# A hybrid decoder step: x joins the down projection in sixteen pieces, with new orders at four places

### What does this kernel compute?

```python
def rmsnorm(x, g):
    y = x * lax.rsqrt(jnp.mean(jnp.square(x), -1, keepdims=True) + EPS)
    return y * g

def mixer_inputs(x, ...):
    proj = rmsnorm(x, norm1_g) @ w_in        # 2048 x 6480: queries, keys, values, gates
...
def finish(x, attn_o, ret_o, gr, w_out, norm2_g, w_up, w_down, final_norm_g):
    rn = ret_o * lax.rsqrt(jnp.mean(jnp.square(ret_o), -1, keepdims=True) + EPS)
    rg = rn.reshape(b, n, RET_HEADS * RET_DV) * jax.nn.silu(gr)
    mixed = jnp.concatenate([attn_o, rg], -1) @ w_out
    x = x + mixed
    u = rmsnorm(x, norm2_g) @ w_up           # 2048 x 8192
    x = x + jnp.square(jax.nn.relu(u)) @ w_down   # 8192 x 2048
    return rmsnorm(x, final_norm_g)
```

### What does the change do?

- x_prompt is loaded in two halves of its columns. Twelve of its sixteen groups of transposes run ahead of the first tile, the other four inside it, and the squares of the second halves come later on ScalarE.
- In the first group up, the last eighth of the products of slots 0 to 3 is held back by up to two slots. The last two squares move to ScalarE, and the inverse root of the second norm is found for tokens on partitions and spread by TensorE.
- The first chunk of the down projection writes its sums to `xr` and does not add. x is loaded one tile at a time into `rb`, in the sixteen groups after that chunk, and VectorE adds one tile in each (`add_mixed`), between `take_a(g, 0)` and the low part of slot 5 (`S_W3`).
- In the last chunk, half of the rows are scaled by ScalarE (`scaled_by_gain`).

```diff
-            def load_x(q):
-                sp.dma_start(xr[:, 4 * q:4 * q + 4, :], x2_dram[:, 4 * q:4 * q + 4, :]).then_inc(s_acc[q], 16)
+            def load_x(f):
+                sp.wait_ge(s_xadd, X_ADDED0 + f)
+                sp.dma_start(rb[:, :], x2_dram[:, f, :]).then_inc(s_acc, 16)
...
             for g in range(GROUPS):
-                if UP_GROUPS <= g < GROUPS - 1:
+                if g == UP_GROUPS:
+                    load_hidden(0, 5)
+                    load_hidden(0, 6)
+                    load_block(g + 1, "21")
                     load_block(g + 1, "11")
-                if g + 2 < GROUPS:
+                elif UP_GROUPS < g < GROUPS - 1:
+                    load_block(g + 1, "11")
+                if g != UP_GROUPS and g + 2 < GROUPS:
                     load_block(g + 2, "22")
...
-                if g == UP_GROUPS:
-                    sp.wait_ge(s_used, done(SLOTS * UP_GROUPS - 1))
-                    load_x(0)
-                    load_hidden(0, 5)
-                    load_hidden(0, 6)
-                if UP_GROUPS <= g < GROUPS - 2:
+                if UP_GROUPS < g < GROUPS - 2:
                     load_block(g + 2, "21")
...
                 if UP_GROUPS <= g < GROUPS - 1:
                     load_block(g + 1, "12")
+                if g == UP_GROUPS:
+                    load_block(g + 2, "22")
+                    load_block(g + 2, "21")
                 if g >= UP_GROUPS:
                     c, gg = divmod(g - UP_GROUPS, DOWN_GROUPS)
-                    if c == 0 and gg < 3:
-                        load_x(gg + 1)
+                    if 1 <= c <= KT // DOWN_GROUPS:
+                        load_x(g - UP_GROUPS - DOWN_GROUPS)
...
+                    if g == 0 and s < 4:
+                        if s == 2:
+                            pe.wait_ge(s_evac, TILE_OUT + KT)
+                        product(g, s, Z[:, bank, 0:HT], hi, lo, 8, True, ready=split[s], ks=range(7))
+                        for t in ((), (), (0, 1), (2, 3))[s]:
+                            hi, lo = tokens_of(t)
+                            product(g, t, Z[:, (x, x + 1, a, x)[t], 0:HT], hi, lo, 8, False, ready=split[t], ks=(7,)
+                                    ).then_inc(s_used, 1)
+                        continue
...
+            def scaled_by_gain(f):
+
+                act.wait_ge(s_td, taken_dve(TAIL_GROUP + f // 4, "XY"))
+                if f >= 4:
+                    act.wait_ge(s_yx, f - 3)
+                act_fn(yt[:, f % 4, :], xr[:, f, :], ACT.Identity, scale=gf[:, f:f + 1]).then_inc(s_yta, 1)
...
+            def add_mixed(f):
+
+
+                dve.wait_ge(s_acc, 16 * (f + 2))
+                dve.wait_ge(s_td, taken_dve(UP_GROUPS + DOWN_GROUPS + f, "A1"))
+                v.tensor_tensor(xr[:, f, :], xr[:, f, :], rb[:, :], ALU.add).then_inc(s_xadd, 1)
+                dve.wait_ge(s_xadd, X_ADDED0 + f + 1)
...
                 if not is_up(g):
                     take_a(g, 0)
+                if UP_GROUPS + DOWN_GROUPS <= g < UP_GROUPS + DOWN_GROUPS + KT:
+                    add_mixed(g - UP_GROUPS - DOWN_GROUPS)
                 low_sum(g, S_W3)
```

More of the change, by code:

```diff
@@ L250, in build @@
         wsum_s = at("wsum_s", 5 * PIECE + 4160, [P, 1024])
-        u1 = at("u1", 2 * PIECE, [P, T])
-        nv = at("nv", 2 * PIECE + 2080, [P, T])
-        ny = at("ny", 2 * PIECE + 4160, [P, T])
+        ndiag = at("ndiag", 2 * PIECE, [P, 5, P])
         ident, cmask = const[:, 0:P], const[:, P:2 * P]
@@ L345, in weight_sum, with turned @@
             return wsum_p
+        def turned(f):
+            b = 4 if f == KT - 2 else 6
+            return Z[:, b, :].rearrange("p (k d) -> p k d", d=P), Z[0:NS, b + 1, 0:P]
         def flat(x):
@@ L353, in build @@
         s_evac = sem("tile_taken")
-        s_x = [sem(f"x_loaded_{u}") for u in range(5)]
+        s_xs = sem("samples_loaded")
+        s_xh = [[sem(f"x_loaded_{u}") for u in range(QB)], [sem(f"x_half_then_x_again_{u}") for u in range(QB)]]
         (s_cst, s_rot, s_gr, s_lng, s_pt, s_set, s_ssq, s_gt, s_gc, s_xt, s_xr, s_a0h, s_a0, s_spill, s_var, s_sqrt,
@@ L384, in build @@
         s_kept = [sem(f"x_kept_{u}") for u in range(2)]
-        s_acc = [sem(f"x_again_{u}") for u in range(4)]
+        s_acc, s_xadd = s_xh[1][0], s_xh[1][1]
+        X_ADDED0 = 16
         s_seg = [[sem(f"hidden_loaded_{c}_{s}") for s in range(SLOTS)] for c in range(2)]
-        (s_hx, s_th4, s_ths, s_tl4, s_h2, s_t3, s_t2s, s_bh, s_bld, s_blp, s_ld, s_sum, s_ta, s_td, s_rel, s_sqh,
+        (s_hx, s_th4, s_ths, s_tl4, s_h2, s_t3, s_t2s, s_bh, s_bld, s_yta, s_ld, s_sum, s_ta, s_td, s_rel, s_sqh,
          s_comb, s_hch, s_hcl, s_hid, s_sqf, s_ssq2, s_p7a, s_scl, s_s22, s_sqx, s_end) = (
@@ L390, in build @@
                 "h2_scaled", "t4_t1_hi", "t4_t1_summed", "t4_t1_lo", "h2_kept", "t3_ready", "t2_summed", "blocks_hi",
-                "blocks_lo", "blocks_lo_pool", "weights_lo_vector", "weights_summed", "taken_scalar", "taken_vector",
+                "blocks_lo", "y_scaled_scalar", "weights_lo_vector", "weights_summed", "taken_scalar", "taken_vector",
                 "hidden_rectified", "hidden_squared", "hidden_summed", "hidden_hi", "hidden_lo", "hidden_stored",
@@ L412, in _ @@
             sp.dma_start(const[:, :], shapes_const).then_inc(s_cst, 16)
[L413 to L417, removed]
+            sp.dma_start(xs_in[:, :], x_sample.rearrange("b o d -> (b o) d")).then_inc(s_xs, 16)
+            for half in range(2):
+                cols = slice(half * D // 2, (half + 1) * D // 2)
+                for tb in range(QB):
+                    if half == 0 and tb == QB - 1:
+                        load_unit(0, 0, rows(w_in, 0, OFF_KA))
+                    sp.dma_start(x_in[:, tb, cols], x_prompt[0, tb * P:(tb + 1) * P, cols]).then_inc(s_xh[half][tb], 16)
             load_unit(1, 1, rows(w_in, 1, OFF_KA))
@@ L565, in _ @@
                         sp.dma_start(hid_dram[g - 1, :, :, part, :], x[:, :, :].bitcast(F32)).then_inc(s_hid, 16)
-                if g < UP_GROUPS:
+                if g < UP_GROUPS - 1:
                     load_block(g + 2, "21")
@@ L683, in _ @@
             pe.wait_ge(s_cst, 16)
-            pe.wait_ge(s_x[4], 16)
+            pe.wait_ge(s_xs, 16)
             for f in range(KT):
@@ L689, in _, with turn_x, x_split_and_turns @@
             turn(G[:, 1, 0:48], graw[:, :], 48).then_inc(s_gt, 1)
-            for tb in range(QB):
[L691 to L699, removed]
+            def turn_x(half, tb):
+                pe.wait_ge(s_xh[half][tb], 16)
+                for q in range(2 * half, 2 * half + 2):
+                    e = 8 * half + 2 * tb + q % 2
+                    if e >= 4:
+                        pe.wait_ge(s_xr, e - 2)
+                    for r in range(4):
+                        last = turn(B[:, e % 4, r * P:(r + 1) * P], x_in[:, tb, (4 * q + r) * P:(4 * q + r + 1) * P], P)
+                    last.then_inc(s_xt, 1)
+            for tb in range(QB):
+                turn_x(0, tb)
+            turn_x(1, 0)
+            turn_x(1, 1)
+            def x_split_and_turns(k):
+                if k in (1, 2):
+                    turn_x(1, k + 1)
+                x_split(k)
+            tile(0, 0, 0, 0, ready=x_split_and_turns)
             def spread_rms():
@@ L731, in qi_tile @@
                 tile(TILE_QI + t, TILE_QI + t, unit_of(TILE_QI + t), unit_of(TILE_QI + t), **kw)
-            tile(1, 1, 2, 2, KIWI, between=spread_rms)
+            tile(1, 1, 2, 2, KIWI, ready=lambda k: spread_rms() if k == 11 else None)
             qi_tile(0, between=lambda: turn_tokens(kt, P, 0, 2))
@@ L928, in spread_squares, with spread_rms2, product @@
                 pe.wait_ge(s_n2, KT + 1)
-                for half in range(2):
-                    last = mm(Z[:, half, 0:HT], ones[:, :], ssum[:, half * HT:(half + 1) * HT])
+                for tb in range(5):
+                    tok = slice(tb * P, min(tb * P + P, T))
+                    last = mm(Z[0:tok.stop - tok.start, 0, tb:tb + 1], ssum[:, tok], ones[:, 0:1])
                 last.then_inc(s_n2m, 1)
-            def product(g, s, out, moving_hi, moving_lo, per, start, ready=None, half=0, of=1):
+            def spread_rms2():
+                pe.wait_ge(s_n2v, 1)
+                pe.wait_ge(s_diag, 2)
+                for tb in range(QB):
+                    mm(Z[:, 0, tb * P:(tb + 1) * P], ones[:, :], ndiag[:, tb, :])
+                mm(Z[:, 1, 0:NS], ones[0:NS, :], ndiag[0:NS, 4, 0:NS]).then_inc(s_rbm, 1)
+            def product(g, s, out, moving_hi, moving_lo, per, start, ready=None, half=0, of=1, ks=None):
                 slot = ring(SLOTS * g + s)
-                for k in range(per):
+                for k in ks or range(per):
                     if ready:
@@ L965, in pair_split, with block_split @@
                 pe.wait_ge(s_tl4, k + 1)
-            def block_split(n):
+            def block_split(first, last):
                 def ready(k):
                     if k in (0, 7):
```

(197 more changed lines are left out.)

### What does the profiler show before the change?

How to read it: one execution, slowest core, us unless ns; L and a number is a source line. 1 busy time by engine, 2 the same in 40 slices (tenths; PEclk the granted TensorE clock), 3 DMA queues, 4 the chain that set the end, 5 groups by cost and what they waited for, 6 DMA issues and landing times.

```text
span 2361.5 us, 45904 instructions
## 1 busy us (share of the span) xinstructions
PE 2299.5 (97%) x18402; PEld 2240.2 (95%) x18402; DVE 1500.5 (64%) x2064; ACT 1012.6 (43%) x1270; POOL 961.4 (41%) x402
## 2 busy tenths in 40 slices
PE   8999999999999999989999999999899999999996
PEld 7978899999999899979999999999899999999996
DVE  5258725555555554677777777777666666666676
ACT  5141222222232423456666666666444333444344
POOL 3422323333333443434444444444344444444442
PEclk9999999999999999989999999999999999999998
DMA  6522313333323354346666676776876656665622
GB/s 224 132 81 81 107 52 87 89 92 92 90 77 84 105 173 139 104 131 193 198 193 194 194 203 197 199 203 203 289 270 216 193 194 198 216 195 193 198 72 82
DMA packets 468303, 367.85 MB, mean 156 GB/s; under 512 B 17890, under 2 KB 435874, under 8 KB 466722
## 3 DMA queue, kind: packets, MB, share of 16 engines
q1 hardware_dynamic: 456082, 351.11, 50.2%
q10 hardware_dynamic: 12064, 14.53, 1.7%
HBM read 287.80 MB, written 77.80 MB: 155 GB/s over the span
## 4 chain that ended last, share of the span: by engine, by line
PE 63%; issue 19%; POOL 13%; DVE 2%; DMA 2%; ACT 1%; SPq 0%; POOLq 0%; ACTq 0%; DVEq 0%
PE psum L680 32%; PE psum L646 30%; POOL w_lo L620 13%; PE psum L677 2%; DMA x_in<-in_x_prompt_dram 1%; DMA w_raw<-in_w_out_dram 1%; DMA raw<-in_w_down_dram 0%; DVE a_lo L1755 0%; DVE score L1565 0%; POOL w_lo L593 0%; DVE yt L1955 0%; ACT relu_p L1082 0%; DVE rk L1433 0%; SPq L490 0%; ACT w_hi L1079 0%
## 5 line engine op out<-in xcount | busy, mean ns | idle before, releaser
L620 POOL TENSOR_TENSOR w_lo<-raw,w_hi 128x1024 fp32r<-128x1024 f32 x256 | 624.5, 2446 | 725.8 <-ACT w_hi L1259 724.1
L680 PE MATMUL psum<-bs,w_hi 128*128 128x260 f32 x3584 | 652.0, 284 | 6.5 <-issue 6.0
L646 PE MATMUL psum<-a_hi,w_hi 128*128 128x260 f32 (+1 forms) x2144 | 616.0, 287 | 6.2 <-DVE a_lo L1457 3.1
L646 PE MATMUL psum<-a_hi,w_lo 128*128 128x260 f32 (+1 forms) x2144 | 608.9, 284 | 0.0
L646 PE MATMUL psum<-a_lo,w_hi 128*128 128x260 f32 (+1 forms) x2144 | 607.3, 283 | 0.0
L593 POOL TENSOR_TENSOR w_lo<-w_raw,w_hi 128x1024 fp32r<-128x1024 f32 (+1 forms) x134 | 325.7, 2433 | 647.0 <-ACT w_hi L1079 647.0
L680 PEld LDWEIGHTS psum<-bs,w_hi 128*128 128x128 f32 x3584 | 557.2, 190 | 7.5 <-issue 7.2
L680 PE MATMUL psum<-bs,w_lo 128*128 128x260 f32 x1792 | 508.7, 284 | 0.0
L646 PEld LDWEIGHTS psum<-a_hi,w_hi 128*128 128x128 f32 (+1 forms) x2144 | 405.7, 189 | 11.5 <-issue 5.0
L646 PEld LDWEIGHTS psum<-a_lo,w_hi 128*128 128x128 f32 (+1 forms) x2144 | 405.5, 189 | 1.9 <-issue 1.9
L646 PEld LDWEIGHTS psum<-a_hi,w_lo 128*128 128x128 f32 (+1 forms) x2144 | 405.6, 189 | 0.0
(11 more groups left out here) (325 smaller groups left out, 3560.1 us busy)
## 6 DMA issues: line engine op xcount, KB each, us to landing
raw<-in_w_up_dram SPq DMA_DIRECT2D x128, 512.0 KB, 6.1
raw<-in_w_down_dram SPq DMA_DIRECT2D x128, 512.0 KB, 4.5
bs<-hidden_blocks SPq DMA_DIRECT2D x56, 1040.0 KB, 9.0
w_raw<-in_w_in_dram SPq DMA_DIRECT2D x100, 512.0 KB, 3.8
hidden_blocks<-hc_hi SPq DMA_DIRECT2D x32, 910.0 KB, 4.6
hidden_blocks<-hc_lo SPq DMA_DIRECT2D x32, 910.0 KB, 8.5
w_raw<-in_w_out_dram SPq DMA_DIRECT2D x32, 512.0 KB, 4.0
x_transposed<-xr ACTq DMA_DIRECT2D x2, 2080.0 KB, 7.9
```

Source lines behind the costliest of these rows:

```text
L620: nc.gpsimd.tensor_tensor(w_lo[:, ring(n), :, :], raw[:, b, :, :], w_hi[:, ring(n), :, :].bitcast(F32), ALU.subtract).then_inc(s_lo, 1)
L646: last_mm = nc.tensor.matmul(out[:, half, :], w[:, slot, k, 0:cols], a[:, k0 + k, half * HT:(half + 1) * HT], start=(first and k == 0 and ...
L680: return nc.tensor.matmul(out, lhsT, rhs, start=start, stop=stop, skip_group_check=True)
```

### How long did it take before?

| | |
|---|---|
| time, median of 3 | 2358.07 us (2356.63 to 2362.09) |
| the profiled execution's own time | 2363.45 us |
| its span | 2361.5 us |
| TensorE busy | 2299.5 us (97%) |
| VectorE, ScalarE, GpSimd busy | 1500.5, 1012.6, 961.4 us |
| 0 to 30 us (x loaded and turned) | TensorE busy 19.39 us, granted clock 0.89 |
| 1040 to 1050, 1050 to 1060 us (first group up) | TensorE busy 7.35 and 10.00 us, clock 0.79 and 0.87 |
| 1660 to 1680, 1680 to 1700 us (first group down) | TensorE busy 16.21 and 17.79 us, clock 1.00 and 0.83 |
| 1800 to 2200 us (groups down) | TensorE busy 400.00 us, clock 1.00 |
| 2280 to 2300 us (last chunk) | TensorE busy 16.85 us, clock 0.83 |
| one product of a slot, 24 matmuls | 2.87 us at full clock (chain that ended last, tail) |

### Faster or slower?

The edit cost 4.9% of the run time.

The kernel with the change takes 2475.08 us (median of 4 runs, 2473.52 to 2477.38) against 2359.67 us for the kernel before: 1.049 times as long, 95% interval 1.0475 to 1.0506. The profiled execution has a span of 2471.7 us.

The account below looks back on a forecast made before the run. The prediction took TensorE, busy 2299.5 of 2361.5 us, to bound the kernel. From 2358 us it took 29 us of gain and added 74 us of waits and 22 us of clock: 2425 us, range 2380 to 2460.

Parts of the forecast that it names:

- the mechanism: Sixteen groups down: x, issued behind the last weight block, delays VectorE's addition and slot 5's low part; 4.6 us lost each.
- the landing of x: Groups with an addition: x, next after a weight block that lands 4.0 us after issue, should land near 1915.7.
- the wait: TensorE at slot 5 in sixteen groups down: start at 1917.6 instead of 1913.0, 4.6 us each, 74 us in all.
- The other links: Same group: GpSimd's low part of slot 6 holds issues until 1911.72; addition takes 0.7 us, slot 5's low part 1.2 us.
- the clock: After TensorE's new waits in sixteen groups down, a lowered clock was to add 22 us.
- the price: Clock lost after a TensorE wait of 3 us: some 1.5 to 3.4 us each.
- the discount: Sixteen groups down: only 22 us of clock loss added, since not every wait need lower the clock.
- the gain: TensorE waits of 8.1, 6.9 and 6.3 us mostly gone with the clock behind them, x by halves some 3 us: 29 us.
- The sum: Whole kernel: 2358 - 29 + 74 + 22 = 2425 us.
- The way to the other side: Groups down: x lands early enough that slot 5 never waits, only gains remain, 2329 us; chance of faster 0.08.

### Why the prediction had the direction and not the size

The prediction was 2425 us in a range of 2380 to 2460; the kernel took 2475.08 us.

- **Right: the mechanism.** It said that the load of x is issued only after the group's last weight block, that this block hangs on GpSimd's low part of slot 6 (the last of a group's seven products) in the same group, and that on VectorE the addition of x stands between the take of slot 2's product (tile A) and the low part of the weights that TensorE needs for slot 5, so that each of sixteen groups down loses time. That is the main cause: with the sixteen loads issued at the head of each group's loads, and nothing else altered, the kernel took 2341.71 us instead of 2475.08 us, 133.4 us less, and with the loads left late but the addition moved to the end of the group it took 2341.76 us. In the changed kernel TensorE waited 99.1 us, sixteen times, for that low part; with early loads not once in these groups. What failed are three sizes in the sum; the landing of x is the largest.
- **Failed: the landing of x, and with it the wait.** The prediction put the landing at 4.0 us after the issue, the median of a weight block of 512 KB, and so the wait at 4.6 us a group and 74 us in all. x took 5.4 us in the median, the wait was 6.2 us a group, and the sum 99.1 us: 25 of the 50 us that were missing. The other links held: in one group read in detail, x was issued 4.47 us after tile A's take began, where the prediction had 4.43 us. The step took the landing of one load on its own and did not count what is issued around it: with the hidden-block loads behind x held back until it had landed, it took 4.4 us, the waits fell to 83.8 us and the time to 2458.24 us. The Trainium skill, "DMA: Bandwidth & Descriptors", section "Queues, rings and completion order", says that on each DMA engine descriptors are consumed in ring order and that a later one may still finish its write before an earlier one. The views here add up all sixteen engines and do not show the order on one of them; they show that loads issued later moved bytes before x had landed, 1.36 MB in the 5.6 us where block and x are 0.79 MB.
- **Failed: the clock.** The prediction read a price of 1.5 to 3.4 us for one such wait from the kernel before, and put 22 us for all sixteen, less than sixteen times the lower of the two, since not every wait need be followed by a lower clock. Each of the sixteen was: the granted clock, 1.00 before every wait, was 0.50 (the level of 1.2 GHz) when the products came back, and each wait cost between 1.4 and 3.1 us of full-speed time, 34.8 us in all. The times agree with that: of the 133.4 us that late loads cost, 99.1 us are the waits, and 34.3 us, 2.1 us a group, are left. So the price was right and the discount was wrong. The Trainium skill, "TensorE: Matmul & The Clock Gate", section "HAM oscillation — how this bites in real kernels", describes a loop that pays for the fallen clock again in every round because each round waits; the trace agrees, with sixteen waits and a clock of 0.50 behind each.
- **Failed: the gain.** The prediction put the gain of the other parts at 29 us. With the loads and additions of x left out it measured 17.6 us, with early loads 17.0 us. Some 3 us were expected from loading x by halves at the start; but the transposes of the index keys, which follow the first two tiles, start at 67.2 us before and at 65.9 to 67.0 us in the kernels with this part. The prediction had the lower clock go away with the waits in the first group up; shorter waits came in their place (2.6, 1.9 and 1.3 us), and the clock was 0.83 from 1020 to 1030 and from 1040 to 1050 us after the change as well. In the profiled executions, the time from the up projection's first product to the down projection's first was 665.3 us before and 660.3 us with early loads, 5.0 us less, though a wait of 8.1 us had gone. The down projection's own products took 671.0 and 656.2 us from first to last, 14.8 us less, and waits of 6.9 and 6.3 us were to go at its start and in its last chunk; the one for scaled rows did go. The other parts of the change were not switched off one by one.
- **The sum.** 2358.74 - 17.0 + 99.1 + 34.3 = 2475.1 us, where the prediction had 2358 - 29 + 74 + 22. The 34.3 us are what the other terms leave, so this sum closes by itself; the 34.8 us read from the clock are the check on it. The three sizes all missed to the same side, and together they make the 50 us.
- **The way to the other side**, 2329 us if x landed early enough, is what the kernel does once x is issued early: 2341.71 us, higher by the part of the gain that did not come.

The row that was missed, in the changed kernel's DMA issues from 1740 to 2200 us (KB each, median us to landing):

```profile
raw<-in_w_down_dram SPq DMA_DIRECT2D x64, 512.0 KB, 4.0
bs<-hidden_blocks SPq DMA_DIRECT2D x28, 1040.0 KB, 7.8
rb<-x_mixed SPq DMA_DIRECT2D x16, 260.0 KB, 5.4
```

A load of half the size takes longer to land than the weight blocks do. 1.0 of the 1.4 us came from sharing the engines with the one or two loads of 1040 KB behind it, as 4.4 us with those held back shows; what the other 0.4 us are stays open.

### What carries over to other kernels?

Where one queue issues loads in a fixed order, a load that depends on nothing should stand ahead of the loads that wait for buffers: behind them it inherits their waits. Here that cost 133 us, where the same loads, issued 15.9 us ahead of the addition, left the kernel within 0.6 us of one without them. An operation that waits for such a load should not stand, in its engine's order, ahead of one that the bounding engine needs soon: moving either end of the link cured it (2341.71 us with the loads early, 2341.76 us with the addition late). When a stall that repeats is priced, the landing time should be read with the traffic that goes out beside the load, and the clock after each stall belongs to the price, here behind all sixteen of them.

### What did the runs show of the hardware that was not expected?

- A wait's price in clock did not follow its length. In the changed kernel, behind waits of 5.6 to 6.5 us, the clock cost between 1.4 and 3.1 us: the longest wait (6.54 us) and the shortest (5.61 us) were both followed by a loss of 1.7 us. With the hidden-block loads held back, behind waits of about 5.2 us (the longest 5.45 us), it cost 1.8 to 2.0 us each. The sums are 34.8 and 30.1 us by the clock, and 34.3 and 2458.24 - 2341.71 - 83.8 = 32.7 us by the times. Both kernels have sixteen such waits; none with fewer, or with much shorter ones, was run.
- The same addition of two operands in SBUF took 0.70 us at the place of the change and 2.23 us at the end of the group, where GpSimd was at work (medians of sixteen). VectorE and GpSimd in the kernel with the addition at the end of the group:

```profile
1883.47 2.23 DVE L2016 TENSOR_TENSOR xr<-xr,rb 128x520 f32<-128x520 f32 x1
...
1882.74 2.40 POOL L630 TENSOR_TENSOR w_lo<-raw,w_hi 128x1024 fp32r<-128x1024 f32 x1 [3.06 <-ACT w_hi L1311]
```

GpSimd's low part ends at 1885.14 us, and the addition ends 0.56 us later, at 1885.70: it looks held until GpSimd was done, though no run took GpSimd's part away. The Trainium skill, "SBUF — State Buffer", section "Who interferes with whom", says that a VectorE instruction with two inputs in SBUF contends with a GpSimd instruction that reads SBUF; the trace agrees, with 2.23 us beside GpSimd and 0.70 us without. It cost no time here, as the two kernels with 0.70 and 2.23 us are 0.05 us apart.
